# Head norms of a differential attention's output: roots in columns, small reciprocals, inverse roots spread to rows through memory

**Profiler page.** One profiled execution on the slowest core, in us unless ns is written; L12 is line 12 of the kernel. 1 busy time (PEld: TensorE's weight loads), 2 busy tenths in 40 slices (PEclk: granted clock), 3 DMA queues, 4 the chain that ended last, 5 costly groups with the idle time before them and its releaser, 6 DMA issues. The chain is left out here.

```text
span 2511.7 us, 31649 instructions
## 1 busy us (share of the span) xinstructions
PE 2314.7 (92%) x10586; PEld 1864.9 (74%) x10586; DVE 1817.9 (72%) x2192; ACT 1285.5 (51%) x1729; POOL 508.1 (20%) x474
## 2 busy tenths in 40 slices
PE   4999997898888699999999679999999999999997
PEld 4767765776665588888888568887877888887886
DVE  6388885666675799999999775444357666664988
ACT  5366764656422488888888561111653333333444
POOL 0660000885000111111110210000024233323000
PEclk7999997999898799999999889999999999999999
DMA  6352121339355799999999944333323223237442
GB/s 255 94 156 53 39 96 44 96 103 332 119 186 202 287 411 412 412 412 412 412 412 411 352 164 143 111 117 127 106 68 92 75 75 96 79 118 261 156 143 109
DMA packets 235997, 486.63 MB, mean 194 GB/s; under 512 B 21619, under 2 KB 127552, under 8 KB 235138
## 3 DMA queue, kind: packets, MB, share of 16 engines
q1 hardware_dynamic: 202130, 365.71, 40.4%
q0 software_dynamic: 27440, 98.62, 11.7%
q10 hardware_dynamic: 6336, 21.11, 2.1%
HBM read 403.30 MB, written 76.56 MB: 191 GB/s over the span
## 5 line engine op out<-in xcount | busy, mean ns | idle before, releaser
L2363 ACT ACTIVATE e_w<-e_raw 128x1024 fp32r<-128x1024 f32 x384 | 406.7, 1062 | 120.8 <-PE e_pgu L113 61.0
L2299 DVE TENSOR_TENSOR e_w<-e_raw,e_w 128x1024 fp32r<-128x1024 f32 x384 | 451.1, 1219 | 16.0 <-ACT e_w L2363 9.3
L113 PE MATMUL e_pgu<-e_w,e_xt 128*128 128x512 f32 x1536 | 360.5, 394 | 4.2 <-DVE e_xt L2307 4.2
L113 PEld LDWEIGHTS e_pgu<-e_w,e_xt 128*128 128x128 f32 x1536 | 287.8, 189 | 64.5 <-DVE e_xt L2307 2.8
L113 PE MATMUL s_ps<-h,s_w 128*128 128x512 f32 x1152 | 266.7, 392 | 3.8 <-DVE h L2739 3.8
L113 PEld LDWEIGHTS s_ps<-h,s_w 128*128 128x128 f32 x1152 | 215.5, 188 | 50.4 <-DVE h L2739 5.1
L113 PE MATMUL w_ps<-w_out,w_ring 128*128 128x512 f32 x1056 | 244.2, 390 | 2.1 <-DVE w_ring L3531 2.1
L113 PEld LDWEIGHTS w_ps<-w_out,w_ring 128*128 128x128 f32 x1056 | 198.0, 188 | 45.2 <-DVE w_out L3538 2.9
L113 PE MATMUL w_ps<-w_out 128*128 128x512 f32 x924 | 211.7, 391 | 2.2 <-DVE w_out L3725 2.1
L113 PEld LDWEIGHTS w_ps<-w_out 128*128 128x128 f32 x924 | 174.4, 189 | 39.4 <-DVE w_out L3723 2.5
L113 PE MATMUL w_ps<-y,w_ring 128*128 128x512 f32 x816 | 196.0, 398 | 4.3 <-ACT w_h L3297 3.0
(11 more groups left out here) (475 smaller groups left out, 4057.5 us busy)
## 6 DMA issues: line engine op xcount, KB each, us to landing
e_raw<-in_w_expert_gate_dram SPq DMA_DIRECT2D x128, 512.0 KB, 12.4
e_raw<-in_w_expert_up_dram SPq DMA_DIRECT2D x128, 512.0 KB, 11.9
e_raw<-in_w_expert_down_dram SPq DMA_DIRECT2D x128, 512.0 KB, 12.3
w_raw<-in_ffn_w_gate_up_dram SPq DMA_DIRECT2D x48, 512.0 KB, 6.0
y_rows<-am_zrow SPq DMA_DIRECT2D x4, 4352.0 KB, 33.0
y_rows<-e_yo ACTq DMA_DIRECT2D x32, 512.0 KB, 6.7
section_rows<-in_ada_w_dram POOLq DMA_DIRECT2D x32, 512.0 KB, 4.0
raw_rows<-in_w_ada_dram POOLq DMA_DIRECT2D x24, 512.0 KB, 3.9
```

Of the source, the lines that this page charges most:

```text
L113: o = pe.matmul(out, stat[i], mov[j], start=start and n == 0, stop=stop and n == 2)
L2299: dve.tensor_tensor(w[1][:, slot % CUT], raw[:, slot], w[0][:, slot % CUT].bitcast(F32), ALU.subtract).then_inc(low, 1)
L2363: act.activation(w[0][:, slot % CUT], raw[:, slot], ACT.Copy).then_inc(high, 1)
```

**Old kernel.**

| | us |
|---|---|
| median of 3 runs (lowest, highest) | 2514.45 (2512.37, 2515.01) |
| the profiled execution's own time | 2513.39 |
| span of its trace | 2511.7 |
| TensorE busy, share of the span | 2314.7, 92% |
| VectorE busy, share of the span | 1817.9, 72% |
| ScalarE busy, share of the span | 1285.5, 51% |

**Computes.**

```python
def rms_norm(x, g):
    xf = x.astype(jnp.float32)
    y = xf * lax.rsqrt(jnp.mean(xf * xf, axis=-1, keepdims=True) + EPS)
    return (y * g.astype(jnp.float32)).astype(x.dtype)
...
        d_out = diff_attention(dq[..., 0, :], dq[..., 1, :], dk[..., 0, :], dk[..., 1, :], dv, lam)
        d_out = (rms_norm(d_out, subln_g[l]) * (1.0 - lambda_init)).reshape(b, s, DIFF_HEADS * DIFF_V_DIM)

        mix = jnp.concatenate([mla_out, d_out], axis=-1) @ w_out[l]
        x = x + gate1[:, None, :] * mix

        h2 = rms_norm(x, norm2_g[l]) * (1.0 + scale2[:, None, :]) + shift2[:, None, :]
        moe = hier_moe(h2, ...)
```

**Modification.** The sums of squares are no longer spread over all partitions. Eight matmuls per head take the squares as weights, every eighth token in one of them, and multiply them by one column of ones: the 1024 sums of a head come out as 128x8. Two heads at a time, one root and one reciprocal work on 128x16 values (`hcol`). POOL writes these inverse roots to memory and reads each head's 1024 values back as a row in every partition (`root`), which `normalise` multiplies by as before. The calls of all engines are put in a new order around this, that of the `modulate` pieces among the output tiles too.

```diff
             @block.gpsimd
             def _(pool):
+                for p in range(2):
+                    pool.wait_ge(inv, p + 2)
+                    pool.dma_start(g.head_inv_dram[2 * p:2 * p + 2].rearrange("h (p t) -> p h t", t=NT), hcol[:, 2 * p:2 * p + 2, :]).then_inc(inv_out, 16)
+                    pool.wait_ge(inv_out, 16 * (p + 1))
+                    for j in range(2):
+                        if p:
+                            pool.wait_ge(done, j + 1)
+                        pool.dma_start(root[:, j, :], g.head_inv_dram[2 * p + j].partition_broadcast(P)).then_inc(inv_row[j], 16)
                 for t in range(pieces):
...
                 def head_squares(h):
                     pe.wait_ge(squared, h + 1)
-                    if h:
-                        pe.wait_ge(rooted, h)
-                    for cols in halves:
-                        o = pe.matmul(spot[:, cols], g.ones[:], sq[:, h % 2, cols], start=True, stop=True)
+                    by_residue = sq[:, h % 2, :].rearrange("p (q t) -> p t q", t=NT)
+                    for t in range(NT):
+                        o = pe.matmul(head_sums(h)[:, t:t + 1], by_residue[:, t, :], g.ones[:, 0:1], start=True, stop=True)
                     o.then_inc(ssq, 1)
...
                 head_squares(0)
+                head_squares(1)
                 for k in range(KD):
...
                     for n in range(3):
                         product(n, k)
-                    if k < HEADS - 1:
-                        head_squares(k + 1)
-                    elif HEADS <= k < KD - 1:
+                        if k == 0 and n < 2:
+                            head_squares(2 + n)
+                    if HEADS <= k < KD - 1:
                         row(k - HEADS)
...
-                def square_root(h):
-                    act.wait_ge(ssq, h + 1)
-                    if h >= 2:
-                        act.wait_ge(done, h - 1)
-                    act.activation(root[:, h % 2, :], spot, ACT.Sqrt, bias=g.eps[:], scale=1.0 / P).then_inc(rooted, 1)
+                def square_roots(p):
+                    act.wait_ge(ssq, 2 * p + 2)
+                    act.activation(hcol[:, 2 * p:2 * p + 2, :].rearrange("p h t -> p (h t)"), spot[:, p * HALF:p * HALF + 2 * NT], ACT.Sqrt,
+                                   bias=g.eps[:], scale=1.0 / P).then_inc(rooted, 1)
...
-                def inverse(h):
-                    dve.wait_ge(rooted, h + 1)
-                    dve.reciprocal(root[:, h % 2, :], root[:, h % 2, :]).then_inc(inv, 1)
+                def inverses(p):
+                    dve.wait_ge(rooted, p + 1)
+                    dve.reciprocal(hcol[:, 2 * p:2 * p + 2, :], hcol[:, 2 * p:2 * p + 2, :]).then_inc(inv, 1)
 
                 def normalise(h):
-                    dve.wait_ge(inv, h + 2)
+                    if h == 0:
+                        dve.wait_ge(inv, 1)
+                    dve.wait_ge(inv_row[h % 2], 16 * (h // 2 + 1))
...
-                modulate(0)
+                for n in range(6):
+                    modulate(n)
                 take(0)
```

More of the change, by code:

```diff
@@ L1496, in attention_out @@
     with ExitStack() as ctx:
-        names = ("w_high w_low squared ssq rooted inv done b_high b_low row_in0 row_in1 row_in2 sums row_out gain_in a_ready x_in0 x_in1 x_in2 "
+        names = ("w_high w_low squared ssq rooted inv inv_out inv_row0 inv_row1 done b_high b_low row_in0 row_in1 row_in2 sums row_out gain_in a_ready x_in0 x_in1 x_in2 "
                  "prod scaled added x_sq x_root x_inv h_scaled h_ready x_out0 x_out1 x_out2 h_out0 h_out1 turned copied logit lg_out lg_turned lg_done "
                  "part_in0 part_in1 step acc_out raw_in0 raw_in1")
-        (w_high, w_low, squared, ssq, rooted, inv, done, b_high, b_low, row_in0, row_in1, row_in2, sums, row_out, gain_in, a_ready, x_in0,
+        (w_high, w_low, squared, ssq, rooted, inv, inv_out, inv_row0, inv_row1, done, b_high, b_low, row_in0, row_in1, row_in2, sums, row_out, gain_in, a_ready, x_in0,
          x_in1, x_in2, prod, scaled, added, x_sq, x_root, x_inv, h_scaled, h_ready, x_out0, x_out1, x_out2, h_out0, h_out1, turned, copied,
@@ L1523, in attention_out @@
         rs = sb("rs", [P, 3, NT])
+        hcol = sb("hcol", [P, HEADS, NT])
         lt = sb("lt", [GROUPS + EXPERTS, 2, P])
@@ L1750, in _ @@
                 square(0)
+                square(1)
                 w_leading(1)
-                square(1)
-                square_root(0)
+                square(2)
+                square(3)
+                square_roots(0)
                 w_leading(2)
-                square(2)
-                square_root(1)
+                square_roots(1)
                 w_leading(3)
-                square(3)
+                w_leading(4)
                 mix_leading(0)
-                w_leading(4)
-                square_root(2)
+                mix_leading(1)
                 w_leading(5)
-                mix_leading(1)
-                square_root(3)
+                mix_leading(2)
                 w_leading(6)
+                mix_leading(3)
                 w_leading(7)
[L1767 to L1771, removed]
+                for i in range(3):
+                    row(i)
                 for n in range(4):
@@ L1850, in _ @@
                 w_rest(1)
-                inverse(0)
+                inverses(0)
                 w_rest(2)
+                inverses(1)
+                w_rest(3)
+                w_rest(4)
                 normalise(0)
-                w_rest(3)
+                normalise(1)
                 mix_rest(0)
-                inverse(1)
-                w_rest(4)
-                normalise(1)
+                mix_rest(1)
+                normalise(2)
                 w_rest(5)
-                mix_rest(1)
-                inverse(2)
+                normalise(3)
+                mix_rest(2)
                 w_rest(6)
-                normalise(2)
+                mix_rest(3)
                 w_rest(7)
[L1865 to L1868, removed]
                 dve.wait_ge(row_out, 2)
@@ L1872, in _ @@
                 dve.wait_ge(a_ready, 1)
-                modulate(0)
+                for n in range(6):
+                    modulate(n)
                 take(0)
-                modulate(1)
                 take(1)
-                modulate(2)
                 modulated(0)
+                modulate(6)
                 take(2)
-                modulate(3)
                 modulated(1)
-                modulate(4)
+                modulate(7)
                 take(3)
[L1884 to L1889, removed]
                 modulate(8)
                 modulate(9)
+                modulate(10)
+                modulated(2)
+                take(4)
+                modulated(3)
+                modulate(11)
+                modulate(12)
                 add_bias(0)
+                modulate(13)
                 take(5)
-                modulate(10)
                 modulated(4)
-                modulate(11)
+                modulate(14)
                 modulated(5)
-                modulate(12)
+                modulate(15)
                 add_bias(1)
-                modulate(13)
                 take(6)
-                modulate(14)
                 modulated(6)
-                modulate(15)
                 modulate(16)
```

6 lines of the change are left out of this document (5 added, 1 removed).

**After the run.** The kernel needs nearly the same time, 0.24% more.

Measured beside the kernel before on the same chip, the changed kernel took 2520.07 us (median of 8 runs, 2515.35 to 2521.71), the kernel before 2513.88 (8 runs): a ratio of 1.0024, 95% interval [1.0014, 1.0034]. That is some 6 us slower (3.5 to 8.5 by the interval). The prediction was 2516.5, in a range of 2507 to 2523. The profiled execution took 2517.77; its span is 2516.1, against 2511.7.

The account below looks back on a forecast made before the run. TensorE was taken to set the stage's pace, with VectorE late for the last two slices. Terms +2.5, -2.6, -1.8 and +3.8 gave +2 us: 2515.4 for the profiled execution, median 2516.5, range 2507 to 2523.

Parts of the forecast that it names:

- slice 7 done: Output projection's last slice on TensorE: done at 717.9 against 715.4, 2.5 us later, though every wait for heads is gone.
- first logits turn: TensorE turning the router's first logits: waits 0.7 us instead of 3.5, level with 754.61 before.
- turning of tiles 2 and 3: TensorE after the first logits: clock stays up, rest of tile 5 takes 2.8 us instead of 4.4, 1.9 ahead.
- 3.5 us a head: One-column squares on TensorE: 16 records a head at half clock, which they do not lift; full clock taken from 683.7.
- rival C: TensorE's squares, read as weights 32 bytes apart, stretch x1.38: +7.3 us, 2521.8; chance 0.10.
- Rival A: One-column squares lift TensorE's clock near 663.3; slice 7 comes 9.7 us ahead of schedule: -7.7, 2506.8; chance 0.17.
- The trip through memory: POOL's write and broadcast of inverse roots: costs nothing, with 8 us of cover or more before TensorE needs the heads.
- piece 10, loaded only after piece 8 (741.7), is added at 747.1: VectorE's piece in front of tile 4, at a usual load of 4.1 us; tile 4 then done at 752.3.
- the terms of -2.6 and -1.8: TensorE's gains from waiting less at the first logits (-2.6 by 754.61) and from the clock staying up (-1.8 to 759.29).
- rival B: Loads of pieces take 7.1 us and hold VectorE before tiles; pieces 10 and 13 each 3: +9, 2523.5; chance 0.18.
- the term of +3.8: Piece 13, now in front of tile 5 on VectorE: tile 5 done at 764.2 against 761.98, +3.8 us.
- The carry to the end: Routing behind the stage is one serial chain behind a barrier, so the stage's 2 us reach the end whole.

Follow-up runs that it names:

- e4: Changed kernel with squares written adjacent, and slices 0 and 1's products in front of the squares of each pair of heads: 2516.78 us, 1.0018 to the kernel before.
- e1: Changed kernel with VectorE's calls behind the row gain in the order of the kernel before: 2514.67 us, 1.0005 to the kernel before.
- e5: Changed kernel with piece 10 moved behind tile 4 and piece 13 behind tile 5: 2511.41 us, 1.0000 to the kernel before.
- e3: Changed kernel with squares written adjacent, in the order TensorE reads them as weights: 2517.16 us, 1.0019 to the kernel before.
- e11: Changed kernel with squares adjacent and pieces 10 and 13 moved behind tiles 4 and 5: 2509.45 us, 0.9991 to the kernel before.

**Why the prediction was right, and where not.**

The time lay in the range, 3.6 us above the figure. The chain was the forecast one at its start and end: the waits for heads go, the squares take their place, piece 13 stands in front of tile 5. Between them a wait that should have gone grew. Places of before are the earlier trace rows, places after have the 0.18 us of the start added.

| step | predicted | measured |
|---|---|---|
| slice 7 done | +2.5 | +1.75 |
| first logits turn | level | +3.5 |
| turning of tiles 2 and 3 | -1.9 | +3.75 |
| tile 5 done | +2.2 | +6.0 |
| turning of tiles 4 and 5 | +1.9 | +4.8 |
| end of the stage | +2 | +4.35 |

**Squares and clock.** "3.5 us a head" was 3.8 for heads 0 and 1 and 3.6 for 2 and 3, and the clock was at 0.50 from 660 to 674 us, as taken. But it did not stay so until 683.7: it rose in the squares of head 3 (1.00 from 677 to 680), fell behind them and rose again near 683.5. The records took 0.226 us at 1.00 (head 3), as they had at 0.50 (head 2). That is rival C's mechanism, and it hid the rise: adjacent records take 0.109 at 1.00 (e4). The Trainium skill (SBUF — State Buffer, the note on cachelines) says that float32 reads more than four elements apart pay a penalty per line; the pairs of rows agree: rival C had priced a stretch of 1.38, and it came to 1.11 at half clock (0.238 against 0.214, 0.226 against 0.204) and 2.07 at full (0.226 against 0.109). Rival A, that these squares lift the clock at once, did not occur: 14 us of them and of products, without a gap, passed at 0.50.

**The trip through memory** was free, as predicted. Its DMA issues:

```profile
po_root<-head_inverses POOLq DMA_DIRECT2D x4, 512.0 KB, 6.1
head_inverses<-po_hcol POOLq DMA_DIRECT2D x2, 8.0 KB, 1.9
```

The broadcasts took 6.1 us where 3.8 was taken; the 8 us of cover held.

**The step that failed** is "piece 10, loaded only after piece 8 (741.7), is added at 747.1". That is the end of its add, which ran from 749.80 to 751.0. The sum used the usual load of 4.1 us, and the load took 7.4; it had no term for the stores of turned rows, which ScalarE issues in the same 2 us. So tile 4 was done at 756.13, not 752.3; the terms of -2.6 and -1.8 never came, because the wait at the first logits turn grew and the clock fell as before. This is rival B at one of its places: its price, 3 us for each piece at a load of 7.1, fits piece 10 (tile 4 3.8 us later than forecast, 3.8 us by the ratios).

**The step behind it** held in its mechanism and not in its size: piece 13's load took 3.8 us and stood in front of tile 5 for 2.5, but the term of +3.8 came to 1.1 (from +3.75 to +4.8). TensorE, itself late, waited only 1.12 us for the second logits, where the schedule had it wait some 3.

That the time lay so near is in part luck. The step to the first logits turn and the one to the turning of tiles 2 and 3 came out 6.4 us worse than forecast together; slice 7 (0.75 better), piece 13's term (2.7) and the rest of the stage (0.5) gave back four of them.

The carry to the end held (4.35 us at the stage's end, 4.4 in the span). The medians differ by 6.2; the interval holds both, and where the rest would stand is not shown by this one pair of executions. That the change without the new order of the pieces gains nothing is shown by e1, and with two pieces back by e5: 26 us of VectorE and the waits of TensorE were bought with squares that cost as much.

**What to carry to other kernels.**

A wide reciprocal taken off one engine is paid for by what replaces it on the engine that bounds: count its matmuls at the clock that they will meet, and give their weights adjacent values (shorter rows in e3; by itself no resolved time here). When calls are moved, ask of each load not only how long such a load usually takes but what else is issued in the same 2 us; a call that waits for a load belongs behind the call that others wait for. And a gain at the head of a stage needs a tail that carries it: the same head of TensorE's work gave 1.5 us, which is not resolved, with the new tail (1.0018 against 1.0024) and 7 with the old one (0.9976 against 1.0005).

**What was not expected of the hardware.**

One-column float32 matmuls with weights 32 bytes apart took 0.226 to 0.238 us a record at half clock and 0.226 at full: heads 2 and 3 of the changed kernel took 3.61 us each, one at 0.50 and one at 1.00 but for its first 0.6 us. With adjacent weights it was 0.204 to 0.214 at half clock and 0.109 at full (e4).

The clock did not rise at the same place of the same work. e3 and e11 have the same head, and up to head 3 every row of it has the same length within 0.01 us; in e3 head 3 then ran at 0.92, in e11 at 0.50 (the clock of e3's and of e11's squares of head 3, then e11's rows):

```profile
676.60:678.50 1.90, 1.90 (x18) 1.90 (x16) 0.00 (x0) 0.00 (x0) 0.00 (x0) 0.92 0.95 308
...
678.60:681.80 3.20, 3.20 (x17) 3.20 (x16) 0.00 (x0) 0.00 (x0) 0.00 (x0) 0.50 0.74 268
...
678.59 3.41 PE L1615 MATMUL po_ps<-ones,po_sq 128*128 128x1 f32 x16
681.86 15.54 PE L113 MATMUL po_ps<-po_w,mix_a 128*128 128x512 f32 x60
```

Slice 7 was 3.1 us later for it in e11, counted from the first matmul; in e5, whose head is the changed kernel's, it was 1.15 later than there. A single execution can therefore not place such an edit to better than some 3 us, and the medians have to.
